# One-layer mixer and expert step: five pieces of work in other places, and sixteen identity products ahead of the experts

**Trace summary.** One profiled execution on the slowest core, in us unless ns is written; L12 is line 12 of the kernel. 1 busy time (PEld: TensorE's weight loads), 2 busy tenths in 40 slices (PEclk: granted clock), 3 DMA queues, 4 the chain that ended last, 5 costly groups with the idle time before them and its releaser, 6 DMA issues. The chain is left out here.

```text
span 1294.9 us, 31025 instructions
## 1 busy us (share of the span) xinstructions
PE 1216.8 (94%) x12604; PEld 829.8 (64%) x12604; DVE 462.1 (36%) x1139; ACT 348.3 (27%) x821; POOL 522.1 (40%) x785
## 2 busy tenths in 40 slices
PE   9999999979999998999998999959999999999990
PEld 8666666646656667787874554446777777777770
DVE  3035543345356614556443113252222222222223
ACT  4003112532243134645532231311111111111114
POOL 7100000020380036887833030015666666667662
PEclk9899999989999998999998999969999999999995
DMA  6111111125202210000065403269999898899838
GB/s 204 33 33 34 34 33 34 33 50 172 67 17 71 53 41 22 14 18 22 13 205 157 131 34 130 57 237 366 311 346 353 261 367 292 258 365 309 266 51 284
DMA packets 139879, 187.09 MB, mean 144 GB/s; under 512 B 37272, under 2 KB 85903, under 8 KB 139786
## 3 DMA queue, kind: packets, MB, share of 16 engines
q1 hardware_dynamic: 123018, 164.87, 37.7%
q0 software_dynamic: 15936, 20.57, 7.7%
q10 hardware_dynamic: 832, 0.33, 0.1%
HBM read 156.41 MB, written 29.32 MB: 143 GB/s over the span
## 5 line engine op out<-in xcount | busy, mean ns | idle before, releaser
L452 PE MATMUL ps<-hT,w_in 128*128 128x352 f32 (+1 forms) x1296 | 395.6, 465 | 2.4 <-ACT cb L690 1.2
L452 PEld LDWEIGHTS ps<-hT,w_in 128*128 128x128 f32 x1296 | 245.9, 191 | 142.6 <-issue 7.2
L2838 POOL DMA_INDIRECT sum_rows<-slot_out,scatter_rows x76 | 121.5, 1599 | 38.7 <-POOL scatter_rows L2837 26.1
L2877 PE MATMUL ps<-qkv,slot_T 128*32 128x256 f32 x1920 | 111.9, 384 | 9.0 <-DVE slot_T L2964 8.2
L2964 DVE TENSOR_TENSOR slot_T<-slot_raw_T,vecs 128x256 f32<-128x256 f32 x75 | 32.3, 431 | 214.9 <-PE ps L2877 214.8
L2877 PEld LDWEIGHTS ps<-qkv,slot_T 128*32 128x32 f32 x1920 | 75.9, 111 | 38.8 <-issue 10.3
L2815 POOL DMA_INDIRECT gathered<-h_rows,gather_rows x79 | 83.4, 1056 | 21.8 <-issue 12.5
L2921 ACT ACTIVATE slot_silu<-ps 128x128 f32<-128x128 f32 x77 | 21.4, 278 | 226.5 <-PE ps L2877 224.3
L2877 PE MATMUL ps<-cb,slot_T 128*32 128x256 f32 x1408 | 80.6, 379 | 0.0
L2877 PEld LDWEIGHTS ps<-cb,slot_T 128*32 128x32 f32 x1408 | 55.4, 110 | 20.5
L2927 ACT ACTIVATE slot_out<-ps,slot_weights 128x256 f32<-128x256 f32 x76 | 36.0, 474 | 112.2 <-PE ps L2888 112.2
(11 more groups left out here) (674 smaller groups left out, 1993.8 us busy)
## 6 DMA issues: line engine op xcount, KB each, us to landing
w_in<-in_w_in SPq DMA_DIRECT2D x28, 512.0 KB, 3.9
qkv<-in_expert_w_gate SPq DMA_DIRECT2D x6, 2048.0 KB
qkv<-in_expert_w_up SPq DMA_DIRECT2D x6, 2048.0 KB
qkv<-in_expert_w_down SPq DMA_DIRECT2D x6, 2048.0 KB, 18.8
cb<-in_expert_w_gate SPq DMA_DIRECT2D x5, 2048.0 KB
cb<-in_expert_w_up SPq DMA_DIRECT2D x5, 2048.0 KB
zg<-in_expert_w_down SPq DMA_DIRECT2D x5, 2048.0 KB
third_w_down<-in_expert_w_down SPq DMA_DIRECT2D x5, 2048.0 KB, 16.3
```

Source lines behind the costliest of these rows:

```text
L452: last = pe.matmul(pbank(b)[:, c, 0:n], w[:, k, :], hT[:, k, c * CH:c * CH + n], start=(k == 0), stop=(k == KD - 1))
L2838: pool.indirect_dma_start(quarter_sums, bass.IndirectOffsetOnAxis(ap=sidx[:, r:r + 1], axis=0), y[r][:], None, compute_op=ALU.add).then_in ...
L2877: last = pe.matmul(gu_bank[c4[c], 0:2 * QF].rearrange("p (x b d) -> p x b d", x=2, d=32), xT[:, k, :], of_quarter(by_block[u][k], c), star ...
```

**Timings so far.**

| what | value |
|---|---|
| profiled execution | 1296.65 us |
| its span | 1294.9 us |
| TensorE busy | 1216.8 us (94%) |
| mean granted clock of TensorE | 0.966 |
| VectorE, ScalarE, GpSimd busy | 462.1, 348.3, 522.1 us |
| longest waits of TensorE: first slot, square sums, the table's inputs | 8.2, 6.9, 5.9 us |
| further waits: `residual_first`, the flip | 2.3, 1.2 us |
| granted clock 20 to 40 us, 60 to 80, 850 to 860, 870 to 880, 900 to 920 | 0.84, 1.00, 0.50, 0.50, 1.00 |

**Reference program.**

```python
def token_mixers(h, p, s_gdn, conv_buf, s_rwkv, h_prev):
    proj = h @ p['w_in']
    qa, ka, va, za, ba, aa, ub, vb = split_cols(proj[..., :C_OFF], AB_SPLITS)
    qkv, new_conv = causal_short_conv(jnp.concatenate([qa, ka, va], axis=-1), conv_buf, p['gdn_conv_w'])
    ...
    q, k = l2norm(q), l2norm(k)
    ...
    pc = proj[..., C_OFF:]
    pc_first = (h_prev.astype(h.dtype) @ p['w_in'][:, C_OFF:])[:, None]
    p_prev = jnp.concatenate([pc_first, pc[:, :-1]], axis=1)
    ...
    mix = jnp.concatenate([o_a, o_b, o_c], axis=-1).astype(h.dtype) @ p['w_out']

def hier_moe(h, p):
    gsel = jnp.argmax(gl, axis=-1)
    ...
    top_v, top_i = lax.top_k(el_sel, TOP_K_IN_GROUP)
    tw = jax.nn.softmax(top_v, axis=-1) * gw
    ...
    for e in range(N_EXPERTS):
        he = jax.nn.silu(h @ p['expert_w_gate'][e]) * (h @ p['expert_w_up'][e])
        y = y + gate[..., e:e + 1] * (he @ p['expert_w_down'][e]).astype(f32)
```

**Modification.**

- A chunk of the projections is 352 columns wide, and 360 only in the third chunk of the c blocks.
- The small transposes of the setup, and VectorE's copies of them, stand before the last two tiles' transposes.
- The square-sum products move by one to three chunks later, and ScalarE's two groups of logarithms for the second norm become one behind `out_shift(2)`.
- In the sample's program the second tile's first projection stands ahead of the masks, the first residual ahead of VectorE's constants, and those constants behind `residual(1, 1)`.
- The ranks of the last two tiles use sums of both choices; the table's products go to two halves of the output partitions in turn, and the two products behind them read all 128 partitions.
- In the experts' program the first slot is copied after two gathers, and TensorE does sixteen products of the identity with itself before it waits for the first slot.

```diff
@@ -447,7 +447,7 @@
                         pe.wait_ge(s.ev, at[b] - 1)
 
                 def chunk(b, c):
-                    w, n = wbuf[weighted.index(b) % 2], CH if c < 2 else CH + NB
+                    w, n = wbuf[weighted.index(b) % 2], CH + NB if b[0] == "c" and c == 2 else CH
                     for k in range(KD):
                         last = pe.matmul(pbank(b)[:, c, 0:n], w[:, k, :], hT[:, k, c * CH:c * CH + n], start=(k == 0), stop=(k == KD - 1))
                     return last
@@ -515,8 +515,6 @@
                     scaled_tile(i)
                 pe.wait_ge(s.hT, 6)
                 chunk("v0", 1)
-                for i in range(7, TILES):
-                    scaled_tile(i)
                 pe.wait_ge(s.vec, 2)
                 pe.wait_ge(s.cs, 16 * (len(ROWS) + 1))
                 pe.transpose(ps[:, 3, 352:352 + NROWS], rowtab, m.ident[0:NROWS, 0:NROWS])
@@ -525,6 +523,8 @@
                 for k in range(KD):
                     last = pe.transpose(ps[:, 3, 288 + NB * k:288 + NB * k + NB], hp_in[:, k * P:k * P + P], m.ident[0:NB, 0:NB])
                 last.then_inc(s.setupT, 1)
+                for i in range(7, TILES):
+                    scaled_tile(i)
                 pe.wait_ge(s.hT, TILES)
                 pe.wait_ge(s.hT, TILES + 1)
                 chunk("v0", 2).then_inc(s.pj, 1)
@@ -629,7 +629,7 @@
                         last.then_inc(s.near_gram, 1)
                     return go
 
-                steps = {("c2", 0): [part(0, 0, 1)], ("c2", 1): [part(0, 2)], ("c2", 2): [part(1, 0, 1)], ("c3", 0): [part(1, 2)],
+                steps = {("c2", 0): [part(0, 0, 1)], ("c3", 0): [part(0, 2)], ("c3", 1): [part(1, 0, 1)], ("c3", 2): [part(1, 2)],
                          ("c6", 0): [part(2, 0, 1)], ("c6", 1): [part(2, 2)], ("c6", 2): [near_grams_a],
                          ("c7", 1): [part(3, 0, 1)], ("c7", 2): [part(3, 2)],
                          ("c4", 0): [near_grams_c(0), near_grams_c(1)], ("c4", 1): [near_grams_c(2), near_grams_c(3)],
@@ -793,9 +793,8 @@
                 act.activation(decA[:], decA[:], ACT.Exp).then_inc(s.near_exp, 1)
                 norm_logs(0, 0, 1, 2)
                 norm_exp(0)
-                norm_logs(1, 0, 1)
                 out_shift(2)
-                norm_logs(1, 2)
+                norm_logs(1, 0, 1, 2)
                 norm_exp(1)
                 square(0)
                 out_shift(3)
@@ -874,14 +873,15 @@
                     if i + 1 < TILES:
                         diagonal(i + 1)
                     channels(i)
+                    if i == 6:
+                        dve.wait_ge(s.setupT, 2)
+                        dve.tensor_copy(vecs[:, KD:NROWS], ps[:, 3, 352 + KD:352 + NROWS])
+                        dve.drain()
+                        dve.tensor_scalar(m.omka[:], vec("rwkv_k_a", 0, 2), -1.0, 1.0, ALU.mult, ALU.add)
+                        dve.tensor_copy(hT[:, :, NTOK:NEXT], ps[:, 3, 288:288 + KD * NB].rearrange("p (k b) -> p k b", b=NB))
+                        dve.tensor_copy(cst[:].rearrange("p a b -> p (a b)"), ps[:, 3, 0:12 * 24]).then_inc(s.hT, 1)
                 for u in range(2):
                     dve.memset(shift[u][:, 0:1], 0.0)
-                dve.wait_ge(s.setupT, 2)
-                dve.tensor_copy(vecs[:, KD:NROWS], ps[:, 3, 352 + KD:352 + NROWS])
-                dve.drain()
-                dve.tensor_scalar(m.omka[:], vec("rwkv_k_a", 0, 2), -1.0, 1.0, ALU.mult, ALU.add)
-                dve.tensor_copy(hT[:, :, NTOK:NEXT], ps[:, 3, 288:288 + KD * NB].rearrange("p (k b) -> p k b", b=NB))
-                dve.tensor_copy(cst[:].rearrange("p a b -> p (a b)"), ps[:, 3, 0:12 * 24]).then_inc(s.hT, 1)
                 dve.wait_ge(s.masks, 1)
                 dve.wait_ge(s.sgT, 1)
                 dve.tensor_tensor(sguT[:], ps[:, 6, :].rearrange("p (h t) -> p h t", h=H), bc(m.causal[:], 1, H), ALU.mult).then_inc(s.sgTd, 1)
@@ -1951,8 +1951,8 @@
         parts = ((0, NT - 1), (NT - 1, TILES))
         counts, totals, table, table4 = ps[:, 6, 0:TILES * NE], ps[:, 3, 0:NE], ps[:, 4, 0:TABLE], ps[:, 5, 0:TABLE]
         table_w = ps[:, 7, 128:128 + TABLE]
-        once = place[0:2 * ROWS_SLOT].rearrange("p c t n -> p (c t n)")[:, 0:TABLE]
-        i4 = route.i4
+        once = place.rearrange("p c t n -> p (c t n)")[:, 0:TABLE]
+        i4, i4w = route.i4, kbm[:, 0, 0:P].rearrange("p (h n) -> p h n", h=H)
         by_group = lambda a: a.rearrange("p h n -> p (h n)")
 
         with nc.Block() as block:
@@ -2006,7 +2006,12 @@
             def _(pool):
                 pool.tensor_copy(i4[0:NS], bc(m.ident[0:NS, 0:NS], 1, H))
                 pool.tensor_copy(l4[:], bc(m.lev[0:NS, 1, 0:NS], 1, H)).then_inc(s.i4, 1)
-                pool.tensor_copy(i4[NS:2 * NS], bc(m.ident[NS:2 * NS, NS:2 * NS], 1, H))
+                pool.drain()
+                pool.memset(i4[BLOCKS[1]], 0.0)
+                pool.drain()
+                pool.tensor_copy(i4[BLOCKS[2]], bc(m.id32[BLOCKS[2]], 1, H))
+                pool.drain()
+                pool.memset(i4[BLOCKS[3]], 0.0)
                 pool.drain()
                 pool.memset(krm[:], 0.0)
                 pool.wait_ge(s.scan, 1)
@@ -2042,6 +2047,12 @@
                     zz = Z[r[h], :, :, h // 2, r[h]]
                     last = pool.tensor_tensor(zz, zz, bc(el[r[h], h // 2, :].rearrange("p (q b) -> p q b", q=2), 3, HC), ALU.mult)
                 last.then_inc(s.zdec, 1)
+                pool.drain()
+                pool.memset(i4w, 0.0)
+                pool.drain()
+                for b in BLOCKS[1::2]:
+                    pool.tensor_copy(i4w[b], bc(m.id32[b], 1, H))
+                pool.drain()
                 pool.wait_ge(s.row, 1)
                 for c in range(2):
                     of_c = slice(c * TILES, c * TILES + TILES)
@@ -2108,19 +2119,18 @@
                     pe.wait_ge(s.chosen, 1)
                     n = (NT - 1) * NE
                     both(counts[:, 0:n], strict[:], slice(0, NT - 1), start=True)
-                    pe.matmul(counts[:, 0:n], m.ones[:], before_t[:, 0:NT - 1].rearrange("p t e -> p (t e)"), start=False, stop=True)
+                    pe.matmul(counts[:, 0:n], m.ones[:], before_t[:, 0:NT - 1].rearrange("p t e -> p (t e)"), start=False, stop=False)
+                    for t in range(NT - 1, TILES):
+                        pe.matmul(counts[:, t * NE:t * NE + NE], m.ones[:], before_t[:, NT - 1], start=False, stop=False)
 
                 def ranks_last():
                     pe.wait_ge(s.chosen, 2)
                     a, b, c = ((NT - 1 + x) * NE for x in range(3))
                     pe.matmul(totals, m.ones[:], before_t[:, NT - 1], start=True, stop=False)
-                    both(totals, m.ones[:], slice(NT - 1, NT))
-                    both(totals, m.ones[:], slice(NT, TILES), stop=True).then_inc(s.tot, 1)
-                    both(counts[:, a:b], strict[:], slice(NT - 1, NT), start=True)
-                    pe.matmul(counts[:, a:b], m.ones[:], before_t[:, NT - 1], start=False, stop=True)
-                    both(counts[:, b:c], strict[:], slice(NT, TILES), start=True)
-                    pe.matmul(counts[:, b:c], m.ones[:], before_t[:, NT - 1], start=False, stop=False)
-                    both(counts[:, b:c], m.ones[:], slice(NT - 1, NT), stop=True).then_inc(s.rank, 1)
+                    pe.matmul(totals, m.ones[:], sels[:, NT - 1], start=False, stop=False)
+                    pe.matmul(totals, m.ones[:], sels[:, NT], start=False, stop=True).then_inc(s.tot, 1)
+                    pe.matmul(counts[:, b:c], m.ones[:], sels[:, NT - 1], start=False, stop=False)
+                    pe.matmul(counts[:, a:c], strict[:], sels[:, NT - 1:TILES].rearrange("p t e -> p (t e)"), start=False, stop=True).then_inc(s.rank, 1)
 
                 def state_in():
                     pe.wait_ge(pre.z, 16 * 2 * H)
@@ -2266,9 +2276,9 @@
                     last.then_inc(s.zo, 1)
 
                 state_in()
+                project(1, 0)
                 masks_by_head()
                 grams_a()
-                project(1, 0)
                 grams_c()
                 flip()
                 project(1, 1)
@@ -2329,11 +2339,11 @@
                     pe.wait_ge(s.rw, c + 1)
                     pe.wait_ge(s.slot, c + 1)
                     for a in range(c * TILES, c * TILES + TILES):
-                        last = pe.matmul(table[0:2 * ROWS_SLOT], Aid[:, a, :], Bcol[:, a, :], start=(a == 0), stop=(a == 2 * TILES - 1))
+                        last = pe.matmul(table[64 * (a % 2):64 * (a % 2) + 64], Aid[:, a, :], Bcol[:, a, :], start=a < 2, stop=a >= 2 * TILES - 2)
                 last.then_inc(s.table, 1)
                 pe.wait_ge(s.once, 1)
-                pe.matmul(table4, by_group(i4[0:NS]), once[0:NS], start=True, stop=True).then_inc(s.table, 1)
-                pe.matmul(table_w, by_group(i4[NS:2 * NS]), once[NS:2 * NS], start=True, stop=True).then_inc(s.table, 1)
```

(68 more changed lines are left out.)

**Forecast.** TensorE sets the end nearly everywhere, so time won ahead of the experts counts fully: 2.1 + 7.5 + 1 + 1 + 1.5 + 2.2 + 1.2 + 1.7 = 18.2 us. Predicted 1278 us, range 1270 to 1286.

**Outcome.** The edit saved 1.5% of the run time.

| | before | after |
|---|---|---|
| median of 4 runs each, in one comparison | 1296.56 us (1295.92 to 1297.51) | 1276.91 us (1276.18 to 1278.30) |
| ratio, 95% interval | | 0.9849 (0.9832 to 0.9866) |
| profiled execution, its span | 1296.65, 1294.9 us | 1276.18, 1274.4 us |
| TensorE busy, mean granted clock | 1216.8 us, 0.966 | 1208.9 us, 0.975 |

A forecast was written before the change was run, and what follows sets the result against it.

The forecast's parts named there:

- square sums: Projections: the 6.9 us wait for ScalarE's logarithm goes, and 1.2 us of slow products behind it; 7.5 us counted for both.
- setup: Transposes at the start: they take a VectorE wait off the setup's end and may spare a slow-clock stretch; about 1 us.
- sample's stage: Sample's program: the 2.3 us wait for the residual goes, but the flip loses its covering projection; net 1 us.
- gather order: Experts' start: first gathered quarter copied after two gathers comes 2 us earlier, but the second slot later; net 1.2 us.
- identity products: Before the first expert products: they fill the 8.2 us idle stretch that slows those products; 1.7 of 2.3 us counted.
- The columns: Projections: eight columns fewer in 16 products of each of 19 blocks, about 0.86 ns a column; 2.1 us.
- Ranks: Routing: ten rank products fall away, the ranks stop waiting for TensorE (0.87), and the totals come earlier; 1.5 us.
- Table: Routing: the table's 6.13 us nearly halve on two column halves, less a full-height second product; 2.2 us.
- The contrary way of the prediction: Square-sum wait returns, flip waits 7 us, identity products overrun first slot by 2 us: about 1300 us; slower end 0.02.

**Why the prediction was nearly right in sum, and where its terms were off.**

It forecast 1278.0 us, and the kernel took 1276.91. The forecast summed eight terms to 18.2 us; the spans differ by 20.5. The sum is nearer than its parts: square sums, setup and sample's stage together won 4.9 us more than forecast, and the other terms, with 0.6 us lost at the end of the span, fell 2.6 short. That these offset in part is luck. Runs of their own tested the square sums, the gather order and the identity products; the other terms are read from the two traces alone.

- **Main cause: the square sums.** TensorE waited 6.93 us in the projections for ScalarE's logarithms, and then ran the next chunk's eight products (16 records in the trace, which the prediction calls 16 products) in 6.09 instead of 5.00 us: the granted clock was 0.50 when the wait ended and is 1.00 there now. With the product two chunks later both are gone: the stretch went from 42.10 to 33.41 us, 8.69 won. The kernel before with only this move took 1287.81 us (1297.08 before in that comparison, span 8.7 us shorter), and the changed kernel with only this move undone took 1287.59. The prediction had the mechanism and counted 7.5, holding some back in case ScalarE or VectorE took it again later. They didn't: ScalarE's logarithms end 2.5 us ahead of the product that needs them. What made them late before was their place in ScalarE's order, behind an activation that waited 7.95 us for VectorE.
- **The columns**: 2.1 predicted. Of the 19 blocks that became narrower, 15 lie in one stretch, which gave 1.61, 0.107 us each, as predicted (2.1 / 19 = 0.11). The last three lie in a stretch that should have gained 0.3 and gained 0.07; where the rest went isn't shown.
- **The setup: 1 predicted, 3.18 measured (2.8 after a later start is taken off).** This term and the sample's stage are missed the most. The prediction named the slow-clock stretch only as a possibility. The wait shrank by 0.55 us, and the third chunk then ran at a clock of 1.00 from 36 to 40 us where it had been at 0.50. That clock did not come in every run: in the two kernels with the square sums undone, whose setup is the changed one, it was 0.59 and 0.66, and the stretch took 27.60 and 27.49 us; in the four other profiled runs of the changed setup it was 1.00 and the stretch took 25.9. The old setup took 29.10 and 29.19 in its two runs. So some 1.5 us of the term came in every run, and the other 1.7 is luck with the clock, whose cause stays open.
- **The sample's stage: 1 predicted, 2.93 measured.** The wait for the residual (2.27) and one behind the masks (0.78) went, and the flip lost its cover as forecast; but it waits only 0.95 us longer (2.11 for 1.16). That is 2.1 net. The prediction took 1.3 off for the flip and did not count the wait behind the masks. Another 0.53 is clock: the slow stretch moved behind the flip, where 8 records take 5.40 us instead of the 5.93 that 8 took ahead of it. The last 0.3 isn't placed.
- **Ranks: 1.5 predicted, 0.92 measured.** The 0.87 us wait went, and from the first of the last ranks' products to the rank operation 1.56 us were won. But the prediction counted ten products fewer, where eight fall away behind the choice of the experts and two come in addition ahead of it: these two take 0.36 more, and TensorE waits 0.27 longer for VectorE, which first adds both choices. The prediction set neither against its gain.
- **Table: 2.2 predicted, 1.84 measured.** The products went from 6.13 to 3.97 us (granted clock 0.54 and 0.50), 0.33 of it a wait for the second group of inputs, and the second product behind them, now over the full height, took 0.37 back. The Trainium skill, page "TensorEngine Tiling (Array Packing)", section "Theoretical Speedup", gives up to twofold for a small dimension of at most 64; the trace agrees with it as a bound, 6.13 / 3.97 = 1.54 times here.
- **Gather order: 1.2 predicted, 0.1 measured.** The step that failed is that an earlier first slot moves the end. With the four gathers put first again the kernel took 1276.99 us in one run, and the third slot started as late after VectorE's rank operation (28.75 against 28.63 us). The copy behind two gathers brings the first slot forward by 0.5 us, not by 2, since the gather itself lands later now (below), so that four gathers ahead keep the copy waiting only 1.00 us behind the landing, where it was 2.12 before; and it puts the third slot's rows back by 3.2 us, so that the third slot starts no earlier. The order wasn't tried without the load that now runs beside the gathers.
- **Identity products: 1.7 predicted, 1.3 measured.** Without them the kernel took 1279.24 us: the first slot stands behind 7.11 us of idle and takes 5.47 us for 64 records instead of 3.66, and the third slot starts 29.91 us after the rank operation instead of 28.63.
- **Not foreseen at all: the first gather got slower.** Ranks and table, which lie between the issue of the first expert's down weights and the gather, got shorter, so the gather now comes 15.44 us behind that load's issue instead of 18.58, runs while it is still under way, and lands 4.38 us after its own issue instead of 2.93. With that load issued behind the gather's landing, it takes 2.97 us, and the kernel took 1274.76 us. Gather order, products and this together: 2.23 us measured where 2.9 was forecast.

The contrary way of the prediction (the square-sum wait back at its new place, 7 us at the flip, products that overrun the first slot by 2 us) happened in none of its three parts: TensorE waits 0 us at the square sums and 2.11 at the flip, and it is idle for 1.12 us between the identity products and the first slot.

**What to carry to other kernels.**

A wait of the bounding engine for a short side product can be cured by moving the product behind as much independent work as the wait is long; here that won the wait plus the slow clock behind it. When work ahead of a gather gets shorter, look at which large load was over by the time of the gather and no longer is: issuing that load behind the gather's landing gave back what it had taken. Filler products could win here no more than one slow slot's excess (1.8 us, of which 1.3 came), and an earlier first item wins nothing where the third one is as late as it was.

**What the runs showed of the hardware.**

- **Products that fill an idle stretch have no fixed length.** Sixteen identity products (32 records) took 5.38, 5.21 and 5.20 us where the clock was at 0.50 when they began, and 3.84 us in the run with the square sums put back, which met it at 1.00. In that run TensorE then stood idle 3.56 us, and the first slot ran slowly (5.35 us for 64 records); behind 0, 1.12 and 1.78 us of idle it took 3.66.
- **The same instructions met different clocks in different runs.** In the setup's window from 36 to 40 us the granted clock was 1.00 in the changed kernel and 0.59 and 0.66 in the two kernels with the square sums put back, whose setup instructions are the same.
- **A small gather beside a large load is slower.** The first gather landed 2.93, 2.94 and 2.97 us after its issue in the three profiled kernels in which no weights were being loaded then (DMA share 0.03 to 0.06 at the issue), and 4.04 to 5.87 us in the five with the load still under way (share 1.02 or 1.03). The Trainium skill, page "DMA: Bandwidth & Descriptors", section "Issuing engines are not separate DMA queues", says that transfers started by different engines run on the same 16 DMA engines and interleave; the trace agrees, as GpSimd's gather lost 1.4 us to SyncE's load.
